# Grouping the fp32r and the bf16 passes of three-pass matrix products

## Chip, cores and metric

The kernel is one program on the 8 cores of one Trainium2 chip. Its time is the device time of the slowest core, in microseconds (us); cores 0 to 3 are one die, cores 4 to 7 the other.

## What is computed

One inference step of a two-layer encoder, over a prompt of 2048 rows (T = 16 tiles of 128) and 16 rows for each of eight samples, width D = 1024. Layer 0 mixes tokens by RWKV-7, layer 1 by windowed attention over a shared K/V. Cut to what matters here:

```python
# layer 0
xr, xw, xk, xv, xa, xg = (x + dx * mu[j] for j in range(6))
r, k, v = xr @ w_in[0], xk @ w_in[1], xv @ w_in[2]
gate = silu(xg @ w_in[3])
...                                     # decay, in-context rates, scan over time
out = ((o + bonus) * gate) @ w_out
# layer 1
qg = x @ w_in                           # q and gate
out = (attention(q, k, v) * silu(gate)) @ w_out
# after each mixer
x = layer_norm(ALPHA * x + out)
x = x + sigmoid(x @ ple_w_gate) * (p @ ple_w_proj)
```

## The kernel before

The kernel runs in stages, each with its own buffers and semaphores, and each ended by all engines: **a1** (keys, decay and rates of layer 0, 17 tiles on every core, 34 half-tile units), **a2** (values and gate of the core's own tiles), **a3** (the scan, 17 tiles; its values for the T - OWN - HALO = 13 leading tiles are computed inside it), **out0** (output product, layer norm, embedding gate, K/V), **b** (attention), **out1** (as out0, for layer 1). A core owns OWN = 2 tiles of the prompt and one halo tile.

The products `k`, `v`, the gates, `q`, both output products and `x @ ple_w_gate` are made of three passes. An operand is cut into a high part of reduced mantissa (dtype float32r, shown by the profile as f32), a low part that holds the rest (float32r), and a rough bf16 copy; a weight into a high float32r part and a low bf16 part. For each of NB = 8 blocks of 128 rows the kernel issues high x w_high, low x w_high, rough x w_low, all summed in one PSUM bank of 128x512 (24 matmuls for a whole product). Each matmul loads 128x128 stationary weights of its own (the PEld records). In most products the activations are stationary and 512 columns of the weight stream past; in `q_block` it is the other way round, with 272 columns.

The order of issue around these is written out by hand. `gemm_of_parts` (L745) makes the whole products: L756 is the high pass, L757 the low, L758 the rough. In a1 `unit` (L435) calls it between a wait for POOL's low part and the two L451/L452 matmuls, followed by transposes of the unit before (`turn_out`, L432), the second low-rank products (L420, L422) and, in the last tiles, the plain fp32 product L209. ACT copies the product out (`ks`, L536) and a long chain on DVE follows, which ends in `kh` (L709), for which the transposes wait. In the first tile of a1 and a2 the product also takes `before(j)`, a wait for the cut of the weights' block pair j // 2 (`wait_for_block`, L801), ahead of block j's three matmuls.

In a3 `values` (L1444) issues one block's three matmuls (L1453, L1454, L1455) as one unit of work; a planner (`plan`, L1459) spreads the 16 units of a tile (two halves of eight blocks) over slots 9 to 22 of the 24 between the steps of a triangular inversion whose matmuls are f16 with 64 moving columns (L1335, L1345, L1347). In b `gate_piece` (L2358) issues two blocks at a time between attention steps, and `q_block` (L2343) a whole product. Stages out0 and out1 call `gemm_of_parts` at L2040 and L2055.

Whole products on a core: 34 in a1, 16 in a2, 16 in out0, 12 in out1, 78 in all; 208 `values` units (26 half-tiles) in a3; 8 of 272 columns and 24 pieces of two blocks in b.

Of the kernel before, what the change touches and what calls it, by code (L numbers as in the profile page):

```python
# [39 lines left out]
NB = D // P  # L40
# [20 lines left out]
def wait(eng, sem, value):  # L61

    if value > 0:
        eng.wait_ge(sem, value)
# [7 lines left out]
def rows(t):  # L72
    return slice(t * P, t * P + P)
# [139 lines left out]
def phase_a1(nc, m, io, out_sems, arena):  # L213
# [5 lines left out]
    with ExitStack() as ctx:  # L219
# [181 lines left out]
        def _(pe):  # L401
# [33 lines left out]
            def unit(t, h):  # L435
                u = t * 2 + h
                if h == 1 and t < T:
                    lora(t + 1)
                pe.wait_ge(low_part_ready, t + 1)
                pe.wait_ge(rough_ready, t + 1)  # L440
                wait(pe, ks_ready, u)
                gemm_of_parts(nc, pk[:, :], parts[t % 2], (wk, wk_low), halves[h],
                              before=(lambda j: cuts.wait_for_block(pe, h, j)) if t == 0 else None).then_inc(k_filled, 1)
                pe.wait_ge(twl_ready, u + 1)
# [300 lines left out]
def gemm_of_parts(nc, out, x, w, cols, before=None):  # L745

    (high, low, rough), (w_high, w_low) = x, w
    n = w_high.shape[1]
    for j in range(n):
        if before:
            before(j)
        nc.tensor.matmul(out, high[:, j, :], w_high[:, j, cols], start=(j == 0), stop=False)  # L756
        nc.tensor.matmul(out, low[:, j, :], w_high[:, j, cols], start=False, stop=False)  # L757
        last = nc.tensor.matmul(out, rough[:, j, :], w_low[:, j, cols], start=False, stop=(j == n - 1))  # L758
    return last

# [268 lines left out]
def phase_a3(nc, m, io, out_sems, arena, wv, wv_low, place, w_out):  # L1029
# [13 lines left out]
    with ExitStack() as ctx:  # L1043
        def sb(name, shape, dtype=F32):
            return ctx.enter_context(nc.sbuf_tensor("a3_" + name, shape, dtype))
# [41 lines left out]
        mix_high = nc.alloc_sbuf_tensor_at("a3_mix_high", [P, NB, P], FP22, offset=place)  # L1087
        place = nc.sbuf_base
        mix = sb("mix", [P, NB, P])
        mix_low = nc.alloc_sbuf_tensor_at("a3_mix_low", [P, NB, P], FP22, offset=place)  # L1090
        mix_rough = sb("mix_rough", [P, NB, P], BF16)
# [203 lines left out]
        def _(pe):  # L1295
# [148 lines left out]
            def values(t, h, j):  # L1444

                if j == 0:
                    if h == 0:
                        pe.wait_ge(low_part_ready, t + 1)
                        pe.wait_ge(rough_ready, t + 1)

                    wait(pe, state_sum, t * 4)
                out, cols = pch[h][:, :], slice(h * HALF, (h + 1) * HALF)
                nc.tensor.matmul(out, mix_high[:, j, :], wv[:, j, cols], start=(j == 0), stop=False)  # L1453
                nc.tensor.matmul(out, mix_low[:, j, :], wv[:, j, cols], start=False, stop=False)  # L1454
                last = nc.tensor.matmul(out, mix_rough[:, j, :], wv_low[:, j, cols], start=False, stop=(j == NB - 1))  # L1455
                if j == NB - 1:
                    last.then_inc(v_filled, 1)

# [353 lines left out]
class Uses:  # L1812
# [5 lines left out]
    def before(self, t, what):  # L1818
        return sum(len(self.order(i)) for i in range(t)) + self.order(t).index(what)
# [391 lines left out]
def head_of(i, c):  # L2211

    return i // 2 * 4 + c * 2 + i % 2


def phase_b(nc, m, io, arena, w_out):
# [10 lines left out]
    with ExitStack() as ctx:  # L2227
# [52 lines left out]
        def turned(t, i):  # L2280

            return FIRST + t * PAIRS + i + 1

        def keys_of(t):

            return (KV, KV - 1) if t == N - 1 else (t, t + 1)

        wv = io["b_w_in"][0].rearrange("(j p) n -> p j n", p=P)
# [44 lines left out]
        @block.tensor  # L2333
        def _(pe):
            def turn(pieces, value):
                i = (value - 1) % 2

                wait(pe, turn_taken, value - 2)
                for src, col in pieces:
                    last = nc.tensor.transpose(pturn[i][:, col:col + P], src, m["ident"])  # L2340
                last.then_inc(turn_filled, 1)

            def q_block(i):  # L2343

                if i % HB == 0:
                    cuts.wait_for(pe, i // HB)
                bank = (pq, pg)[i % 2]

                wait(pe, q_ready, i - 1)
                high, low, rough = (a[:, :, 0:USED] for a in xT)  # L2350
                cols = slice(i * P, (i + 1) * P)
                for j in range(NB):
                    nc.tensor.matmul(bank[:, 0:USED], wq[:, j, cols], high[:, j, :], start=(j == 0), stop=False)
                    nc.tensor.matmul(bank[:, 0:USED], wq[:, j, cols], low[:, j, :], start=False, stop=False)
                    last = nc.tensor.matmul(bank[:, 0:USED], wq_low[:, j, cols], rough[:, j, :], start=False, stop=(j == NB - 1))
                last.then_inc(q_filled, 1)

            def gate_piece(t, i):  # L2358
                h, first = i // HB, i % HB * 2
                if first == 0:  # L2360
                    if t == 0:
                        cuts.wait_for(pe, 2 + h)

                    wait(pe, gate_ready, t * 2 + h)
                high, low, rough = (a[:, :, rows(t)] for a in xT)
                for j in (first, first + 1):
                    nc.tensor.matmul(pg[:, :], high[:, j, :], wg[:, j, halves[h]], start=(j == 0), stop=False)
                    nc.tensor.matmul(pg[:, :], low[:, j, :], wg[:, j, halves[h]], start=False, stop=False)
                    last = nc.tensor.matmul(pg[:, :], rough[:, j, :], wg_low[:, j, halves[h]], start=False, stop=(j == NB - 1))
                if j == NB - 1:  # L2370
                    last.then_inc(gate_filled, 1)

            def scores(t, i):

                wait(pe, s_ready, t * 2 * PAIRS + (i * 2 - 2))
                if t == 0 and i == 0:
                    pe.wait_ge(q_ready, NB)
                    pe.wait_ge(q_zeroed, 1)
                if t == N - 1 and i == 0:
                    pe.wait_ge(cache_loaded, 48)  # L2380
                half = slice(i % 2 * HD, (i % 2 + 1) * HD)
                for c in range(2):
                    for k, tile in enumerate(keys_of(t)):
                        last = nc.tensor.matmul(ps[i % 2][:, (c * 2 + k) * P:(c * 2 + k + 1) * P], qT[half, i // 2 * 2 + c, rows(t)],
                                                kT[tile][half, i // 2, :], start=True, stop=True)
                last.then_inc(s_filled, 1)

            def weighted(t, i):
                if i % HB == 0:

                    wait(pe, o_ready, t * 2 + (i // HB - 1))
                pe.wait_ge(turn_taken, turned(t, i))
                for c in range(2):
                    col = head_of(i, c) % HH * HD
                    for k, tile in enumerate(keys_of(t)):
                        last = nc.tensor.matmul(po[i // HB][:, col:col + HD], pT[i % 2][:, c * 2 + k, :],
                                                v[tile][:, i // 2 * HD:(i // 2 + 1) * HD], start=(k == 0), stop=(k == 1))
                last.then_inc(pv_filled, 1)

            def step(t):  # L2400
                for i in range(PAIRS + 2):
                    if i < PAIRS:
                        scores(t, i)
                    if 1 <= i <= PAIRS:
                        n = i - 1
                        pe.wait_ge(e_ready, t * 2 * PAIRS + (n * 2 + 2))
                        turn([(s[n % 2][:, c, k * P:(k + 1) * P], (c * 2 + k) * P) for c in range(2) for k in range(2)], turned(t, n))
                    if 2 <= i:
                        weighted(t, i - 2)
                    if i < PAIRS:  # L2410
                        gate_piece(t, i)

            count = 0
            for t in range(N):
                pe.wait_ge(x_loaded[t], 16)
                for i in range(2):
                    count += 1
                    turn([(x[t][:, (i * HB + j) * P:(i * HB + j + 1) * P], j * P) for j in range(HB)], count)
            for tile in range(KV):
                pe.wait_ge(kv_loaded[tile], 48)  # L2420
                for i in range(2):
                    count += 1
                    turn([(kd[tile][:, 2 * i + g, :, :].rearrange("n c d -> n (c d)"), g * P) for g in range(2)], count)
            pe.wait_ge(turn_taken, FIRST)
            pe.wait_ge(rough_ready, N)
            for i in range(NB):
                q_block(i)
            for t in range(N):
                step(t)
# [257 lines left out]
```

## Time and profile before

| | us |
|---|---|
| device times of three runs | 2149.52, 2253.1, 2151.2 |
| their median | 2151.2 |
| span of the profiled execution (core 7) | 2144.7 |
| median less that span | 6.5 |
| spans of the eight cores | 2119.6 to 2144.7 |
| TensorE matmul busy | 1850.3 (86% of the span) |
| VectorE busy | 1243.2 (58%) |

The span runs from the first to the last instruction of the slowest core; a device time has some microseconds around it. The profiled execution's page gives the span alone, so the 6.5 us between it and the median of the three runs stands for what lies around it. Records of matmuls overlap: a matmul's duration includes its pipeline, and the distance from one start to the next is what the engine spends on it.

### The profile page before, as it was taken

What the parts mean: (1) busy time and instruction counts of PE and PEld (TensorE: products, weight loads), DVE (VectorE), ACT (ScalarE), POOL (GpSimd) and SP (SyncE); (2) the same over time, 40 slices, a digit from 0 to 9 for tenths busy, and PEclk for the clock granted to TensorE, in tenths of its full rate; (3) what the DMA queues carried; (4) which work ended last, traced back from release to release, by engine and by line L of the source; (5) the groups of instructions that cost most, each with busy time, mean ns of one, the idle gap of its engine ahead of it and who ended that gap; (6) DMA issues with size and microseconds to landing.
All of it is one profiled execution on the core that took longest, in us unless ns stands there. A gap on an engine that the chain in (4) does not pass through costs nothing. (4 is left out here: it accounts for less than half of the span.)

```text
span 2144.7 us, 34427 instructions; the slowest of 8 cores (2119.6 to 2144.7 us)
## 1 busy us (share of the span) xinstructions
PE 1850.3 (86%) x13668; PEld 1348.2 (63%) x13668; DVE 1243.2 (58%) x1985; ACT 906.4 (42%) x1513; POOL 601.1 (28%) x425
## 2 busy tenths in 40 slices
PE   6888898899679499999999999888888599589788
PEld 4555565555345377778777777787777355377544
DVE  6988788877585555565556655645514442245342
ACT  5776676655352244443344444422202232344231
POOL 4444444433244332233223232213201032100010
PEclk8988888899889799999999999998865799698789
DMA  5423222255561622333333322425223620532141
GB/s 168 153 104 114 99 107 104 105 198 173 178 234 70 138 70 71 93 76 71 80 80 74 86 70 61 103 72 138 86 87 108 224 76 20 169 107 69 36 156 34
DMA packets 171675, 228.50 MB, mean 107 GB/s; under 512 B 55942, under 2 KB 96678, under 8 KB 171516
## 3 DMA queue, kind: packets, MB, share of 16 engines
q1 hardware_dynamic: 171516, 226.29, 35.4%
q8 instruction: 110, 1.80, 0.4%
q14 instruction: 49, 0.40, 0.1%
HBM read 164.38 MB, written 61.88 MB: 105 GB/s over the span
## 5 line engine op out<-in xcount | busy, mean ns | idle before, releaser
L1522 ACT CAST a_tu<-a_pm 128x512 f16<-128x512 f32 x198 | 116.8, 590 | 339.7 <-PE a_pu L1347 339.7
L1657 DVE TENSOR_TENSOR a_sc<-a_psc,masks 128x512 f32<-128x512 f32 x136 | 92.3, 689 | 184.7 <-PE a_psc L1307 178.2
L1601 POOL TENSOR_TENSOR a_sc<-a_sc,masks 128x512 f32<-128x512 f32 x68 | 99.4, 1462 | 334.4 <-DVE a_sc L1657 334.4
L756 PE MATMUL a_pk<-a_wk,a_mix_high 128*128 128x512 f32 x272 | 156.5, 575 | 0.0
L1696 DVE TENSOR_TENSOR a_mp<-a_pm,masks 128x512 f16<-128x512 f32 x198 | 129.9, 683 | 45.8 <-PE a_pm L1335 45.6
L1345 PE MATMUL a_pm<-a_tu,a_mp 128*128 128x64 f16 x1584 | 121.6, 194 | 19.5 <-DVE a_mp L1696 18.4
L1345 PEld LDWEIGHTS a_pm<-a_tu,a_mp 128*128 128x128 f16 x1584 | 108.4, 99 | 32.7 <-DVE a_mp L1696 31.4
L1347 PE MATMUL a_pu<-a_mp,a_tu 128*128 128x64 f16 x1584 | 121.1, 194 | 0.0
L1522 ACT CAST a_tu<-a_pu 128x512 f16<-128x512 f32 x198 | 118.5, 598 | 0.0
L1864 POOL TENSOR_TENSOR out_z<-out_z,out_par 128x1024 f32<-128x1024 f32 x7 | 16.6, 2369 | 353.2 <-DVE out_z L1859 353.2
L1453 PE MATMUL a_pch<-wv,a_mix_high 128*128 128x512 f32 x208 | 107.7, 518 | 7.6 <-issue 7.0
L1347 PEld LDWEIGHTS a_pu<-a_mp,a_tu 128*128 128x128 f16 x1584 | 102.4, 98 | 14.8 <-issue 0.6
L1305 PE MATMUL a_psc<-a_bd_b,a_fac_a 128*128 128x256 f32 x272 | 91.2, 418 | 22.9 <-DMA a_bd_a<-factors 21.2
L757 PE MATMUL a_pk<-a_wk,a_mix_low 128*128 128x512 f32 x272 | 108.5, 399 | 0.0
L758 PE MATMUL a_pk<-a_wk_low,a_mix_rough 128*128 128x512 bf16 x272 | 107.2, 394 | 0.0
L517 ACT COPY a_stage<-a_pout 128x512 f32<-128x512 f32 x110 | 63.3, 582 | 69.2 <-PE a_pout L432 68.6
L1710 DVE TENSOR_TENSOR a_ufin<-a_psc,a_tu 128x512 f32<-128x512 f32 x68 | 47.0, 692 | 75.2 <-PE a_psc L1375 75.2
L591 POOL TENSOR_TENSOR a_tw<-a_tw,a_one 128x512 f32<-128x512 f32 x34 | 38.5, 1133 | 170.2 <-ACT a_tw L493 170.2
L1335 PEld LDWEIGHTS a_pm<-a_tu,a_na 128*128 128x128 f16 x1584 | 71.1, 99 | 23.8 <-ACT a_tu L1522 6.8
L1382 PE MATMUL a_pch<-a_tok,a_sc 128*128 128x64 f32 (+1 forms) x544 | 85.2, 284 | 0.0
L1609 POOL TENSOR_TENSOR a_n_low<-a_sc,a_na 128x512 f16<-128x512 f32 x68 | 79.8, 1204 | 16.4 <-PE a_pm L1363 16.4
L1454 PE MATMUL a_pch<-wv,a_mix_low 128*128 128x512 f32 x208 | 82.6, 397 | 0.0
(352 smaller groups left out, 5388.4 us busy)
## 6 DMA issues: line engine op xcount, KB each, us to landing
factors<-a_stage SPq DMA_DIRECT2D x110, 256.0 KB, 2.3
a_wr<-in_a_w_in SPq DMA_DIRECT2D x8, 2048.0 KB, 8.9
a_xs<-in_x_tiles SPq DMA_DIRECT2D x21, 516.0 KB, 4.1
tok_b<-a_bh SPq DMA_DIRECT2D x34, 256.0 KB, 2.1
tok_k<-a_kh SPq DMA_DIRECT2D x34, 256.0 KB, 2.1
a_fac_a<-factors SPq DMA_DIRECT2D x17, 512.0 KB, 4.2
a_bd_b<-factors SPq DMA_DIRECT2D x34, 256.0 KB, 4.5
a_fac_k<-factors SPq DMA_DIRECT2D x17, 512.0 KB, 6.6
```

The lines of the kernel that those rows point to most:

```text
L756: nc.tensor.matmul(out, high[:, j, :], w_high[:, j, cols], start=(j == 0), stop=False)
L757: nc.tensor.matmul(out, low[:, j, :], w_high[:, j, cols], start=False, stop=False)
L758: last = nc.tensor.matmul(out, rough[:, j, :], w_low[:, j, cols], start=False, stop=(j == n - 1))
L1305: nc.tensor.matmul(out[:, 0:2 * P], fac_a[t % 2][:, j, :], bd_b[:, j, :, :].rearrange("p e t -> p (e t)"), start=True, stop=True)
L1345: nc.tensor.matmul(pm[g][:, cols].rearrange("p (n c) -> p n c", c=b), mp[l][:, h, :], half_cols(tu_t[:, h, 0, :], b, 0), start=True, stop= ...
L1347: last = nc.tensor.matmul(pu[g][:, cols].rearrange("p (n c) -> p n c", c=b), tu_t[:, h, 0, :], half_cols(mp[l][:, h, :], b, 1), start=True ...
L1382: last = nc.tensor.matmul(pch[j // 4][:, cols], lhsT(h), rhs[0:keys(c), h * HD:(h + 1) * HD], start=False, stop=(i == len(n) - 1))
L1453: nc.tensor.matmul(out, mix_high[:, j, :], wv[:, j, cols], start=(j == 0), stop=False)
L1522: last = nc.scalar.copy(half_cols(tu[t % 2][:, group[g], i, :], b, i), src)
L1601: nc.gpsimd.tensor_tensor(a, a, m["ident"].unsqueeze(1).to_broadcast([P, 4, P]), ALU.subtract).then_inc(nega_ready, 1)
L1657: nc.vector.tensor_tensor(sc[:, 0:2 + t % 2:1 + t % 2, 2 * j:2 * j + 2, :], psc[j % 2][:, :].rearrange("p (i e c) -> p i e c", i=2, e=2), ...
L1696: nc.vector.tensor_tensor(half_cols(mp[l][:, group[g], :], b, 1), pm[g][:, :].rearrange("p (h n c) -> p h n c", h=HH, c=b), mask, ALU.mult ...
```

## The change

Only the order of matmuls within a product changes; their number, operands and waits stay. The rough passes of all blocks follow the high and low passes of all blocks. In a3 the 24 passes of a half-tile are put in that order and dealt out three to a unit, as before. In b's gate the grouping is within a piece of two blocks.

```diff
@@ gemm_of_parts
             before(j)
         nc.tensor.matmul(out, high[:, j, :], w_high[:, j, cols], start=(j == 0), stop=False)
         nc.tensor.matmul(out, low[:, j, :], w_high[:, j, cols], start=False, stop=False)
+    for j in range(n):
         last = nc.tensor.matmul(out, rough[:, j, :], w_low[:, j, cols], start=False, stop=(j == n - 1))
     return last
@@ values (a3)
                 out, cols = pch[h][:, :], slice(h * HALF, (h + 1) * HALF)
-                nc.tensor.matmul(out, mix_high[:, j, :], wv[:, j, cols], start=(j == 0), stop=False)
-                nc.tensor.matmul(out, mix_low[:, j, :], wv[:, j, cols], start=False, stop=False)
-                last = nc.tensor.matmul(out, mix_rough[:, j, :], wv_low[:, j, cols], start=False, stop=(j == NB - 1))
+                passes = [(mix, wv, k) for k in range(NB) for mix in (mix_high, mix_low)] + [(mix_rough, wv_low, k) for k in range(NB)]
+                for i in range(3 * j, 3 * j + 3):
+                    mix, weight, k = passes[i]
+                    last = nc.tensor.matmul(out, mix[:, k, :], weight[:, k, cols], start=(i == 0), stop=(i == 3 * NB - 1))
@@ q_block (b)
                     nc.tensor.matmul(bank[:, 0:USED], wq[:, j, cols], low[:, j, :], start=False, stop=False)
+                for j in range(NB):
                     last = nc.tensor.matmul(bank[:, 0:USED], wq_low[:, j, cols], rough[:, j, :], start=False, stop=(j == NB - 1))
@@ gate_piece (b)
                     nc.tensor.matmul(pg[:, :], low[:, j, :], wg[:, j, halves[h]], start=False, stop=False)
+                for j in (first, first + 1):
                     last = nc.tensor.matmul(pg[:, :], rough[:, j, :], wg_low[:, j, halves[h]], start=False, stop=(j == NB - 1))
```

## Rows read from the trace of the kernel before

**Rows 1.** The page's busy time, and spans of the fastest and the slowest core.
```profile
PE 1850.3 (86%) x13668; PEld 1348.2 (63%) x13668; DVE 1243.2 (58%) x1985; ACT 906.4 (42%) x1513; POOL 601.1 (28%) x425
core 2: 2119.6 us, clock 0.907
core 7: 2144.7 us, clock 0.895
```

**Rows 2.** Busy time by stage, core 7: stretch, length, engines, PEclk, DMA share, GB/s.
```profile
24.00:410.00 386.00, 339.33 (x1499) 225.90 (x1498) 326.24 (x439) 263.56 (x411) 168.68 (x103) 0.85 0.31 111
410.00:570.00 160.00, 147.90 (x582) 83.37 (x581) 116.07 (x182) 85.63 (x140) 57.22 (x38) 0.96 0.54 181
...
599.00:690.00 91.00, 86.59 (x362) 48.89 (x362) 63.69 (x97) 35.66 (x42) 47.82 (x68) 0.97 0.40 139
...
717.00:1466.00 749.00, 695.31 (x8135) 574.00 (x8134) 439.86 (x766) 292.32 (x534) 226.85 (x157) 0.98 0.35 83
...
1680.00:1846.00 166.00, 148.91 (x569) 81.50 (x568) 57.00 (x100) 48.03 (x67) 37.82 (x16) 0.94 0.29 97
1846.00:2036.00 190.00, 152.08 (x856) 116.54 (x856) 83.75 (x154) 81.25 (x179) 0.84 (x1) 0.80 0.32 98
2036.00:2144.70 108.70, 90.13 (x360) 51.21 (x360) 38.64 (x56) 30.20 (x39) 14.22 (x6) 0.91 0.31 98
```

**Rows 3.** Waits of PE and DVE, a1, 100 to 410 us: total, times, longest.
```profile
PE a_pout L432 <- DVE a_kh L709: 28.4, 11, 2.8
PE a_pincl L451 <- POOL a_tw_low L595: 7.7, 10, 0.8
...
DVE a_kku L661 <- ACT a_ks L536: 14.3, 10, 1.8
```

**Rows 4.** Timeline inside one product of a1: start, us, engine, line, operands.
```profile
200.40 0.39 PE L758 MATMUL a_pk<-a_wk_low,a_mix_rough 128*128 128x512 bf16 x1
...
200.63 0.19 PEld L757 LDWEIGHTS a_pk<-a_wk,a_mix_low 128*128 128x128 f32 x1
200.86 0.40 PE L757 MATMUL a_pk<-a_wk,a_mix_low 128*128 128x512 f32 x1
201.09 0.10 PEld L758 LDWEIGHTS a_pk<-a_wk_low,a_mix_rough 128*128 128x128 bf16 x1 [0.27 <-issue]
...
203.18 0.39 PE L758 MATMUL a_pk<-a_wk_low,a_mix_rough 128*128 128x512 bf16 x1
```

**Rows 5.** Timeline, a3: six f16 matmuls in a row, the first and the last.
```profile
819.83 0.22 PE L1363 MATMUL a_pu<-a_tu,a_n_low 128*128 128x128 f16 x1
...
820.11 0.22 PE L1362 MATMUL a_pu<-a_tu,a_na 128*128 128x128 f16 x1
```

**Rows 6.** Timeline, out0: two neighbouring weight loads of the plain fp32 product.
```profile
1762.09 0.19 PEld L209 LDWEIGHTS out_pkv<-out_w_kv,out_cT 128*128 128x128 f32 x1 [0.24 <-issue]
1762.52 0.19 PEld L209 LDWEIGHTS out_pkv<-out_w_kv,out_cT 128*128 128x128 f32 x1 [0.24 <-issue]
```

**Rows 7.** Timeline, a3: one `values` unit between f16 steps.
```profile
765.39 0.19 PEld L1453 LDWEIGHTS a_pch<-wv,a_mix_high 128*128 128x128 f32 x1
...
765.50 0.19 PEld L1454 LDWEIGHTS a_pch<-wv,a_mix_low 128*128 128x128 f32 x1
...
765.98 0.40 PEld L1335 LDWEIGHTS a_pm<-a_tu,a_na 128*128 128x128 f16 x5
766.20 0.28 PE L1335 MATMUL a_pm<-a_tu,a_na 128*128 128x64 f16 x4
```

**Rows 8.** Waits of PE, first tile of a2.
```profile
PE a_pg L756 <- DVE a_wg_low L796: 3.0, 2, 1.7
```

**Rows 9.** Busy time of two tiles of a1, columns as in Rows 2.
```profile
219.00:249.50 30.50, 26.89 (x117) 18.13 (x116) 25.11 (x35) 20.30 (x33) 12.90 (x9) 0.83 0.29 104
280.70:308.00 27.30, 23.74 (x117) 15.58 (x117) 23.04 (x31) 17.97 (x29) 11.21 (x8) 0.94 0.31 112
```

## The prediction

> **What bounds the kernel.** I read the page first: TensorE is busy 86% of the span and no other engine over 58% [rows 1], but that is an average over stages. So next the busy time by stage [rows 2]. In a2, in a1's last tiles, in a3's first 13 tiles and in out0, TensorE is busy for 90% and more, and the next engine for at most 73%: there the order of matmuls sets the time. In a1 from 24 to 410 us TensorE has 339 us and VectorE 326 us of 386 us: two engines share the bound. The waits of that stretch say how. TensorE waits 28.4 us, mostly once a tile, for the end of VectorE's chain (`kh`), and 7.7 us, once a tile, for POOL's `tw_low`, right behind the product of one of the two units; VectorE waits 14.3 us, once a tile, for the copied product `ks` [rows 3]. So of a tile's two products one stands on the loop (VectorE waits for it) and the other is followed by a wait that swallows what it saves. The spans differ by 25 us between cores that do the same work, the longer one with a lower mean clock [rows 1]: the slowest core's clock is part of the time.
>
> **What a pass costs now.** The timeline of one product shows it at full clock [rows 4]. Start to start, four blocks of three passes take 203.18 - 200.40 = 2.78 us, 0.695 us a block. A fp32r weight load begins as soon as the matmul ahead of it streams, so it marks that moment: the low pass's load begins at 200.63, its matmul at 200.86. That is 0.23 us for the high pass. The rough pass's load is not pulled ahead; it begins at 201.09, when the low pass is through, 0.23 us on. The rest, 0.695 - 0.46 = 0.235 us, is the rough pass together with the change of kind. What would a 16-bit pass cost behind another of its kind? Six f16 matmuls of 128 columns start 0.28 us apart over five steps, 0.056 us each, weight loads included [rows 5]; 128 columns at 2.4 GHz are 0.053, so the surplus is under 3 ns, and 512 columns come to 0.216 us. One row has it directly for 512 columns: behind the rough pass of a `values` unit the next load starts at 765.98 and its matmul at 766.20, 0.22 us [rows 7].
>
> **The change, term by term.** No instruction is added or removed, no wait moves to another engine, no DMA moves.
>
> *Whole products.* Before: 8 x 0.695 = 5.56 us. After: 16 fp32r passes, 8 rough ones, one change of kind in place of eight. Seven times the rough pass falls from 0.235 (0.231, if the fp32r pass is 0.232 before rounding) to 0.216: 15 to 19 ns each, I take 17, 0.12 us a product. The bounds: nothing, if the 0.23 of an fp32r pass inside a long row becomes 0.24; and 8 x 0.695 - 24 x 0.216 = 0.38 us if the fp32r passes too fall to the rate of the 16-bit ones. No fp32r row of more than two is in the trace; the nearest long row is plain fp32, whose loads start 0.43 us apart for two sweeps of 512 columns [rows 6], so there the load hides in every step. That is why I take 0.23 to stay.
>
> *a1:* 14 tiles up to 425 us, one product each on the loop: 14 x 0.12 = 1.7 us; the other product's gain goes into POOL's wait. In the last tiles TensorE hardly waits (148 of 160 us busy, rows 2), so 8 x 0.12 = 1.0 us.
>
> *a2:* 12 products of tiles 1 to 3 back to back: 1.4 us. In the first tile the weights arrive in pieces of two blocks, and TensorE waits for them [rows 8]. `before` now stands ahead of the fp32r passes alone, so after the last piece there are 4 fp32r and 8 rough passes (2.65 us), not 6 passes (1.4 us). The third product is so exposed, but a wait of 1.7 us for the fourth product's first piece covers it. In the fourth the wait is ahead of its third piece: 12 passes then become 16, 0.8 us more. Net 0.6 us gained. In a1's first tile nothing waits for pieces.
>
> *a3:* a half-tile's eight units become five of three fp32r passes, one mixed, two of three rough passes. A unit takes 0.81 us today, from its first load (765.39) to the next f16 matmul (766.20) [rows 7]; 0.11 us of that is the first fp32r load, which the short f16 matmul ahead does not hide (765.39 to 765.50). A rough-only unit behind f16 needs 0.03 + 3 x 0.216 = 0.68: 0.13 us gained. Behind a plain fp32 matmul (three of the four rough-only units of a tile) the load was hidden already: about 0.04 us gained. An fp32r-only unit ends with the change to the f16 step and saves none: 0.017 us lost. Per tile: 0.13 + 3 x 0.04 + 2 x 0.016 - 8 x 0.017 = 0.15 us, over 13 tiles 1.9 us, all on the path (695 of 749 us busy, rows 2).
>
> *out0, out1:* 28 products, 3.3 us; the first ones of each stage sit in a chain product, norm, transposes, where they count fully, and some others ahead of waits; I take 2.8 us.
>
> *b:* eight products of 272 columns and 24 pieces with one change of kind less each: 56 + 24 changes at 0.017 = 1.4 us, of which I take 0.9, as TensorE is only 80% busy there [rows 2].
>
> Sum: 1.7 + 1.0 + 0.6 + 1.9 + 2.8 + 0.9 = 8.9 us. The profiled span of 2144.7 becomes 2135.8; with the 6.5 us between span and median, 2142 us.
>
> **Rivals.** *Forecast (0.62):* 2133 to 2149; the changes of kind go, at 10 to 25 ns each, and TensorE's stages carry them over.
>
> *The fp32r passes too reach the 16-bit rate (0.12).* Then the 14 to 16 ns over 0.216 belong to neighbouring bf16 loads and vanish in a long row. 0.38 us a product: 78 x 0.38 = 30 us, of which three quarters are on the path, 22; a3's units 208 x 3 x 0.015 = 9; b 3. Together 34 us: 2117. Against it: the high pass, between two fp32r loads, shows 0.23 already [rows 4].
>
> By the Trainium skill (TensorE: Matmul & The Clock Gate, "Back-to-back issue gap") any pass of N columns takes N / 2.4 + 2.5 ns warm, 216 ns for 512, whatever its type, which is this rival's world. The f16 row agrees with it (56 ns at 128 columns); the fp32r rows, at 230, do not.
>
> *Nothing to gain (0.13).* The 0.235 is the rough pass itself, or what TensorE saves goes into waits as in a1. 2151.
>
> *The clock (0.08).* In a1 TensorE's gap before the transposes is followed by a stretch at half clock in most tiles: a tile with it takes 30.5 us at a mean clock of 0.83, one with less of it 27.3 us at 0.94 [rows 9]. A faster TensorE in a loop that VectorE half bounds waits longer, and can fall to half clock in the tiles that now escape, or once more in b. Each such tile costs 3.2 us, so three to five on the slowest core give 2152 to 2160. It can as well go the other way, which widens the range below.
>
> *Slower: fp32r loads in a long row are not hidden (0.05).* Two in a row are all the trace shows. If from the third on each waited for its load (0.11 us, rows 7), a product would be 14 x 0.11 = 1.5 us longer; 62 products' worth on the path, 95 us, and 130 units of a3, 14 us: about 2250. It turns the sign once an fp32r pass in a long row costs 9 ns more than the 0.23 now (0.12 / 14), and passes 2% at 50 ns more. The plain fp32 row speaks against it [rows 6].
>
> By the Trainium skill (same page, "Step-by-step: what each phase is for") TensorE pulls a weight load ahead of matmuls in flight when it goes to the background buffer, whatever the run's length; that speaks against this rival, and the rough pass's load, which starts only at 201.09, shows that it does not hold across a change of kind.
>
> **Numbers.** Predicted 2142, the forecast's. From 2149 down the forecast holds 0.62; the range is stretched up over "nothing to gain" and most of the clock's cases to 2158, and down to 2125, for a gain per change of up to 25 ns and a few a1 tiles that escape half clock; it leaves out the array-rate and the exposed-load case. About 2% (43 us) is what a measurement of this kernel can tell from no change. Faster by over that: 0.05 (the array-rate rival with luck in the clock). Slower: 0.05. Within: 0.90.
>
> **What the profile after would show.** In a product the fp32r starts stand 0.23 apart in all of the first 16 passes, with the loads hidden; the rough ones 0.216; one PEld idle gap before the first rough load in place of eight; first pass to next instruction 5.44 instead of 5.56 us. In a1 TensorE's wait for `tw_low` grows by 0.1 us a tile and `ks` wait of VectorE shrinks by as much. Rough-only units of a3 at 0.68 us behind f16. I am wrong in size if fp32r starts stand at 0.216 or over 0.24 apart, and wrong in kind if rough passes stay at 0.23 without a change of kind between them.

## The result, and the profile after

| | before | after |
|---|---|---|
| median of the runs, us | 2151.5 | 2130.6 |
| ratio, after to before | | 0.9905 (95%: 0.9887 to 0.9922) |
| span of the profiled execution, slowest core | 2144.7 | 2127.1 |
| spans of the eight cores | 2119.6 to 2144.7 | 2104.6 to 2127.1 |

The change made the kernel 0.95% faster, 20.9 us, where 9 us were forecast: the right sign and inside the range, but more than twice the size. A second comparison with more runs (below) gave 0.9941 (0.9918 to 0.9965), 13 us. In some executions the cores of one die run at a lower granted clock and the time is longer (2253.1 us before, 2256.0 after); the medians include those runs and the ratios leave them out, so that the first ratio rests on three runs of each kernel.

The page's busy line and the slowest core, as in [rows 1]:

```profile
PE 1816.9 (85%) x13587; PEld 1391.9 (65%) x13668; DVE 1241.3 (58%) x1985; ACT 906.4 (43%) x1513; POOL 602.6 (28%) x425
core 6: 2127.1 us, clock 0.900
```

VectorE's work is what it was; TensorE's busy time fell by 33 us. That figure must not be read as time saved: in a1 a high pass, whose record begins early when a rough pass is ahead of it, had a mean record of 575 ns and now has 411 ns. What a pass costs is the distance between starts. Here is one whole product of a2 in the changed kernel, with the columns of [rows 4]:

```profile
641.85 0.58 PE L756 MATMUL a_pg<-a_wg,a_mix_g_high 128*128 128x512 f32 x1
642.27 0.39 PE L757 MATMUL a_pg<-a_wg,a_mix_g_low 128*128 128x512 f32 x1
642.50 0.39 PE L756 MATMUL a_pg<-a_wg,a_mix_g_high 128*128 128x512 f32 x1
...
643.88 0.39 PE L756 MATMUL a_pg<-a_wg,a_mix_g_high 128*128 128x512 f32 x1
...
645.47 0.39 PE L757 MATMUL a_pg<-a_wg,a_mix_g_low 128*128 128x512 f32 x1
645.70 1.90 PE L759 MATMUL a_pg<-a_wg_low,a_mix_g_rough 128*128 128x512 bf16 x8
647.25 0.58 PE L756 MATMUL a_pv<-wv,a_mix_v_high 128*128 128x512 f32 x1
```

From the first pass to the next product's first: 647.25 - 641.85 = 5.40 us, against 8 x 0.695 = 5.56 before [rows 4]. From 642.27 to 643.88 seven fp32r passes take 1.61 us, 0.230 each; from 643.88 to 645.47 another seven take 1.59, 0.227. The eight rough passes and the return to fp32r fill 645.70 to 647.25, 1.55 us where eight at 0.216 would be 1.73: a high pass's record starts early by 0.18, behind a rough pass, as it did before. The weight loads of the fp32r row, of which the slower rival was afraid, start with the matmul ahead and are hidden:

```profile
642.27 0.19 PEld L756 LDWEIGHTS a_pg<-a_wg,a_mix_g_high 128*128 128x128 f32 x1
642.50 0.19 PEld L757 LDWEIGHTS a_pg<-a_wg,a_mix_g_low 128*128 128x128 f32 x1
642.73 0.19 PEld L756 LDWEIGHTS a_pg<-a_wg,a_mix_g_high 128*128 128x128 f32 x1
```

In a3 two of the new units, a rough-only one between f16 steps (first three rows, weight loads and matmuls) and an fp32r-only one (last three):

```profile
764.08 0.34 PEld L1457 LDWEIGHTS a_pch<-wv_low,a_mix_rough 128*128 128x128 bf16 x3
764.11 0.81 PE L1457 MATMUL a_pch<-wv_low,a_mix_rough 128*128 128x512 bf16 x3
764.75 0.31 PE L1336 MATMUL a_pm<-a_tu,a_na 128*128 128x64 f16 x5
...
769.31 0.19 PEld L1457 LDWEIGHTS a_pch<-wv,a_mix_high 128*128 128x128 f32 x1
769.55 0.39 PE L1457 MATMUL a_pch<-wv,a_mix_high 128*128 128x512 f32 x1
770.01 0.20 PE L1346 MATMUL a_pm<-a_tu,a_mp 128*128 128x64 f16 x1
```

The rough-only unit takes 764.75 - 764.08 = 0.67 us from its first load to the next f16 matmul, against 0.81 for a mixed one [rows 7].

The waits of a1, 100 to 410 us, as in [rows 3]:

```profile
PE a_pout L432 <- DVE a_kh L709: 27.8, 10, 2.8
PE a_pincl L451 <- POOL a_tw_low L595: 9.1, 10, 0.9
DVE a_kku L661 <- ACT a_ks L536: 10.2, 8, 1.6
```

As the prediction said, the wait for `tw_low` grew (7.7 to 9.1 us) and VectorE's for `ks` shrank (14.3 to 10.2, in 8 occurrences for 10). These rows are of two different cores, the slowest of each execution; over all eight cores the two waits are 7.0 to 7.8 and 7.8 to 15.6 us before, and 9.1 to 12.0 (one core 3.7) and 3.1 to 10.3 after.

**Where the time went.** One core's stages are no measure, since cores with the same work differ by 25 us. So I took for each stage the median over the cores, with TensorE's first matmul of the stage as its start, and how much of the stage the records show at half clock. "Two profiles" pools the two executions of either kernel (16 cores).

| stage | before, first profile | after, first profile | before, two profiles | after, two profiles | forecast |
|---|---|---|---|---|---|
| a1, first 14 tiles | 434.8 | 431.4 | 435.1 | 430.0 | -1.7 |
| a1, rest | 167.4 | 167.2 | 167.4 | 168.4 | -1.0 |
| a2 | 117.1 | 116.6 | 117.3 | 116.9 | -0.6 |
| a3 to its last value | 632.9 | 629.8 | 633.1 | 629.8 | -1.9 |
| a3, rest | 326.2 | 326.0 | 326.8 | 325.9 | 0 |
| out0 | 171.3 | 169.0 | 171.3 | 169.2 | } -2.8 |
| out1 | 102.6 | 100.7 | 102.8 | 100.8 | } |
| b | 180.4 | 174.2 | 178.8 | 174.2 | -0.9 |
| half clock in b | 58 | 45 | 53 | 48 | |
| whole span | 2135.9 | 2117.5 | 2133.5 | 2121.1 | -8.9 |

In the first pair of profiles the largest fall is in b, 6.2 us where 0.9 was forecast, together with 13 us less of half clock. That was the first thing to settle.

Two rows of the table show less than they seem to. The fall in a1's first 14 tiles is within chance: e1 and e3 below, in which a1 is as before, have 430.7 and 431.5 us there. And in a2 the forecast's 0.6 us is met by luck. Its 12 products behind the first tile gained, 61.0 us from the first to the last of them before and 59.3 after, but the first tile, where the weights arrive in pieces, went from 28.7 to 31.4 us (31.0 in the second profile), 2.3 to 2.7 us for the 0.8 forecast. The fp32r passes now reach a piece earlier than it is there: the tile's second product, which the forecast left out, takes 6.50 us for 5.47, and the fourth 8.10 for 7.07 (medians over the cores, first profiles). The waits for pieces in that tile, as in [rows 8], on the changed kernel's core 7:

```profile
PE a_pg L756 <- DVE a_wg_low L797: 3.4, 3, 2.1
```

There are three of them where [rows 8] has two. Over all profiles but those of e6 and e7 the whole stage has the same mean with the products grouped and not grouped, 117.0 us.

### The profile page after: what moved, and what is told of

The parts are those of the page before. It is cut to its first block and busy times, and to the rows that moved or that the text cites. A ratio compares the mean times of both kernels' runs of the same rounds, so it can differ in the third digit from the quotient of the medians.

```text
span 2127.1 us, 34346 instructions; the slowest of 8 cores (2104.6 to 2127.1 us)
## 1 busy us (share of the span) xinstructions
PE 1816.9 (85%) x13587; PEld 1391.9 (65%) x13668; DVE 1241.3 (58%) x1985; ACT 906.4 (43%) x1513; POOL 602.6 (28%) x425
## 5 line engine op out<-in xcount | busy, mean ns | idle before, releaser
L1659 DVE TENSOR_TENSOR a_sc<-a_psc,masks 128x512 f32<-128x512 f32 x136 | 92.4, 690 | 181.5 <-PE a_psc L1308 172.5
L1603 POOL TENSOR_TENSOR a_sc<-a_sc,masks 128x512 f32<-128x512 f32 x68 | 99.3, 1461 | 325.9 <-DVE a_sc L1659 325.9
L756 PE MATMUL a_pk<-a_wk,a_mix_high 128*128 128x512 f32 x272 | 111.9, 411 | 1.5 <-POOL a_mix_low L600 1.5
L1457 PE MATMUL a_pch<-wv,a_mix_high 128*128 128x512 f32 x208 | 92.4, 444 | 7.6 <-issue 7.0
L595 POOL TENSOR_TENSOR a_tw_low<-a_tw,a_tw_high 128x512 fp32r<-128x512 f32 x34 | 57.6, 1694 | 93.9 <-ACT a_tw_high L502 93.9
```

Of the source, the lines that this page charges most:

```text
L1457: last = nc.tensor.matmul(out, mix[:, k, :], weight[:, k, cols], start=(i == 0), stop=(i == 3 * NB - 1))
L1603: nc.gpsimd.tensor_tensor(a, a, m["ident"].unsqueeze(1).to_broadcast([P, 4, P]), ALU.subtract).then_inc(nega_ready, 1)
L1659: nc.vector.tensor_tensor(sc[:, 0:2 + t % 2:1 + t % 2, 2 * j:2 * j + 2, :], psc[j % 2][:, :].rearrange("p (i e c) -> p i e c", i=2, e=2), ...
```

## The experiments

"Ratio" is to the kernel before, in runs on the same chip, with its 95% interval.

**The parts alone (e1, e2, e3), and the kernel before again (e0).** The edits are the diff's own parts: `q_block` and `gate_piece`; `gemm_of_parts`; `values`.

> The grouping in stage b alone (q_block and gate_piece). Theory A (the surplus of 12 us over the forecast sits in b, whose median over the cores fell from 180.4 to 174.2 us with 13 us less half clock): this alone gives 5 to 8 us, b at 173 to 176 us at 42 to 48 us of half clock. Rival R (half clock in b is chance from core to core and run to run): this gives 0.5 to 2 us and b stays spread over 174 to 189 us.

> The grouping in gemm_of_parts alone (78 whole products of a1, a2, out0, out1). By the two traces a whole product in a back-to-back row takes 5.395 us in place of 5.547, so 0.15 us each: 8 to 10 us if three quarters are on the path. Theory A expects stage b unchanged at 178 to 182 us; rival R expects b anywhere from 174 to 182 although nothing in it is changed.

> The grouping in a3's values alone. The prediction's term was 1.9 us; the median of a3's first 13 tiles fell by 3.1 us from before to after. Both theories: 2 to 4 us in that stage and nothing elsewhere but chance.

> The kernel before once more, unchanged, for a second profile of all cores. Theory A: stage b again at a median of 178 to 182 us with 55 us or more of half clock. Rival R: the median moves by 3 us or more without any change, towards 175.

| | median, us | ratio | b: median over cores, us (half clock) |
|---|---|---|---|
| kernel before, beside them | 2145.6 | | |
| e1, attention only | 2142.9 | 0.9990 (0.9967 to 1.0013) | 172.5 (45) |
| e2, products only | 2136.1 | 0.9960 (0.9936 to 0.9984) | 175.5 (49) |
| e3, values only | 2141.3 | 0.9993 (0.9966 to 1.0019) | 179.6 (64) |
| e0, before again | 2149.5 | 1.0004 (0.9980 to 1.0028) | 174.4 (47) |

e0 changes nothing, and b moved from 180.4 to 174.4 us. Theory A, that the surplus sits in b, falls, although e1 taken alone has b where theory A had it (172.5 us, 45 at half clock, for 173 to 176 at 42 to 48); the rival, chance in b's half clock, stands. The spread is inside one execution too. These are two cores of the kernel before, over stage b, columns as in [rows 2]:

```profile
1852.60:2041.60 189.00, 154.04 (x864) 118.09 (x864) 85.14 (x156) 83.57 (x183) 0.84 (x1) 0.80 0.34 105
...
1852.70:2027.50 174.80, 141.06 (x865) 108.32 (x865) 85.15 (x156) 83.77 (x183) 0.84 (x1) 0.87 0.36 112
```

Core 7 (first) takes 189.0 us at a mean granted clock of 0.80, core 5 174.8 us at 0.87, with the same instructions: the first prediction's sum was made against a core that had drawn the longest b of eight. Of the kernels run, those with b unchanged (before, e0, e2, e3 and e8 below) have b at 174.4 to 180.4, 177 on the mean; those with b grouped (after, e1, e4 to e7, e9, e10) at 172.5 to 177.6, 175.6 on the mean. So some 1.5 us of the 6.2 belong to the change, if that.

Only e2's effect is clear of noise by itself, 8.5 us. By their ratios the parts give 2.1, 8.5 and 1.5 us, 12 together. e3's stage is surer than its total: a3 to its last value took 629.0 us against 633.1, 4 us.

**The change again (e4), and its order in a3 improved (e5).** e4 is the changed kernel. e5's edit:

```diff
-                passes = [(mix, wv, k) for k in range(NB) for mix in (mix_high, mix_low)] + [(mix_rough, wv_low, k) for k in range(NB)]
+                fine = [(mix, wv, k) for k in range(NB) for mix in (mix_high, mix_low)]
+                rough = [(mix_rough, wv_low, k) for k in range(NB)]
+                order = ("fff", "fff", "fff", "rrr", "fff", "rrf", "fff", "rrr") if h == 0 else ("fff", "fff", "rrr", "fff", "fff", "rrr", "fff", "frr")
+                passes = [(fine if kind == "f" else rough).pop(0) for kind in "".join(order)]
```

> The changed kernel once more, with more runs and beside the kernel before. The three parts alone gave 2.1, 8.5 and 1.5 us, 12 us together. Theory S (the parts add up; the first comparison's 21 us held some 8 us of chance in which cores fall to half clock): ratio 0.993 to 0.996, 9 to 15 us. Rival I (the parts help one another): 18 to 23 us again, ratio 0.989 to 0.992.

> The changed kernel with a3's rough-only units moved to the places behind f16 matmuls (order of kinds by unit: first half fff fff fff rrr fff rrf fff rrr, second half fff fff rrr fff fff rrr fff frr). An fp32r-only unit behind f16 pays 0.11 us for its first load and a rough-only one 0.03; behind plain fp32 both loads are hidden. Theory P (the price of a unit is its neighbours' kinds): 0.33 us a tile, 3 to 5 us less in a3's first 13 tiles than the changed kernel's 629.8 us, and as much in the whole. Rival (only the number of changes of kind counts): no gain or 0.5 us lost, since there are two more changes of kind in a half-tile.

e4: 2141.3 against 2152.9 us, ratio 0.9941 (0.9918 to 0.9965). 0.59% is 12.7 us, the 12 of the parts added up, as theory S said; rival I's 0.989 to 0.992 is met only by the edge of the interval, and as two of the three parts are within noise, the sum is a weak proof that the parts don't help one another. The first comparison's 20.9 us and this 12.7 are the same change; their intervals just meet at 0.992.

e5: 2133.2 us, ratio 0.9918 (0.9887 to 0.9950), and a3 to its last value at 626.2 us against 629.8 (e4: 630.1). 3.6 us for moving the same 24 passes among the same 8 units: theory P holds, and the rival (fewer changes of kind is all) falls, for e5 has more of them. A unit's price is what its first load finds ahead of it.

**Smaller groups (e6) and another order inside the fp32r row (e7).** In `gemm_of_parts`, e6:

```diff
-    for j in range(n):
-        if before:
...
+    for first in range(0, n, 2):
+        for j in (first, first + 1):
+            if before:
+                before(j)
+            nc.tensor.matmul(out, high[:, j, :], w_high[:, j, cols], start=(j == 0), stop=False)
+            nc.tensor.matmul(out, low[:, j, :], w_high[:, j, cols], start=False, stop=False)
+        for j in (first, first + 1):
+            last = nc.tensor.matmul(out, rough[:, j, :], w_low[:, j, cols], start=False, stop=(j == n - 1))
```

and e7 has three loops over j: high, low, rough.

> gemm_of_parts in four groups of two blocks (4 fp32r, 2 rough passes, four times over). In the changed kernel the fp32r starts in a row stand 225, 230, 236, 229, 232, 231 and then 226 to 227 ns apart. Theory T (an fp32r pass is slower for its first six or so in a row after another kind and then settles): rows of four never settle, passes stay at 225 to 236, a product in a2 takes 5.47 to 5.50 us. Rival L (each change of kind costs the same 22 ns, (5.547 - 5.395) / 7): 5.395 + 3 x 0.022 = 5.46 us.

> gemm_of_parts with all high passes, then all low ones, then the rough ones, so that the moving weight differs in every fp32r pass and the two that share it are eight passes apart. Theory T: the row of 16 fp32r passes settles as before, 5.39 to 5.40 us a product. Rival M (the pass that reads the same moving columns again is the cheap one): starts stay at 230 or more, 5.44 us or more.

One group of four fp32r and two rough passes of e6, and the start of the next (a2, core 4):

```profile
653.09 0.58 PE L757 MATMUL a_pg<-a_wg,a_mix_g_high 128*128 128x512 f32 x1
653.51 0.40 PE L758 MATMUL a_pg<-a_wg,a_mix_g_low 128*128 128x512 f32 x1
653.74 0.39 PE L757 MATMUL a_pg<-a_wg,a_mix_g_high 128*128 128x512 f32 x1
653.97 0.39 PE L758 MATMUL a_pg<-a_wg,a_mix_g_low 128*128 128x512 f32 x1
654.20 0.61 PE L760 MATMUL a_pg<-a_wg_low,a_mix_g_rough 128*128 128x512 bf16 x2
654.46 0.58 PE L757 MATMUL a_pg<-a_wg,a_mix_g_high 128*128 128x512 f32 x1
```

Six passes take 654.46 - 653.09 = 1.37 us here, and a2's later back-to-back products 5.467 us. But core 4, the slowest, is the exception. On the other seven cores these products take 5.493 us, as core 4's own did before a stretch at a granted clock of 0.81. One of their groups, and the start of the next (core 3):

```profile
652.92 0.58 PE L757 MATMUL a_pv<-wv,a_mix_v_high 128*128 128x512 f32 x1
653.34 0.39 PE L758 MATMUL a_pv<-wv,a_mix_v_low 128*128 128x512 f32 x1
653.57 0.40 PE L757 MATMUL a_pv<-wv,a_mix_v_high 128*128 128x512 f32 x1
653.80 0.40 PE L758 MATMUL a_pv<-wv,a_mix_v_low 128*128 128x512 f32 x1
654.04 0.60 PE L760 MATMUL a_pv<-wv_low,a_mix_v_rough 128*128 128x512 bf16 x2
654.30 0.58 PE L757 MATMUL a_pg<-a_wg,a_mix_g_high 128*128 128x512 f32 x1
```

Here the starts stand 0.23, 0.23 and 0.24 apart, and on core 4 0.23 three times. Why one kernel has the two spacings stays open: cores 5 to 7 had stretches at 0.81 as well and came back to 5.493.

With 5.547 us for eight groups, 5.493 for four and 5.394 for one, going from eight to four saves 0.054 us, 14 ns a change of kind, and from four to one 0.099 us, 33 ns a change. That is no line: theory T (5.47 to 5.50) holds, and rival L (5.46), by which each change costs the same, falls; only core 4 comes near it. Rows of four fp32r passes don't settle, and the larger part of the gain comes with the long row.

e7's product, all high, all low, all rough (core 6), as the timeline merges it:

```profile
682.67 2.19 PE L756 MATMUL a_pg<-a_wg,a_mix_g_high 128*128 128x512 f32 x8
684.69 1.98 PE L758 MATMUL a_pg<-a_wg,a_mix_g_low 128*128 128x512 f32 x8
686.51 1.90 PE L760 MATMUL a_pg<-a_wg_low,a_mix_g_rough 128*128 128x512 bf16 x7
688.06 0.81 PE L756 MATMUL a_pv<-wv,a_mix_v_high 128*128 128x512 f32 x2
```

688.06 - 682.67 = 5.39 us, and the eight low passes take 1.82 us, 0.227 each, though every one streams other columns than the one ahead. Rival M falls: which pass shares its moving weight does not matter. The single times of e6 and e7 (2148.1 and 2146.0 us) tell nothing.

**The clock in a1 (e8, e9, e10).** The prediction's clock rival said that TensorE's gap before the transposes brings a stretch at half clock. To test it, that gap is filled: ahead of the wait for `kh`, once a tile, 11 extra matmuls on constants into PSUM that a1's first 13 tiles don't use. Nothing reads what they write. e8 is the kernel before with this edit, e9 the changed kernel, e10 e5's.

```diff
                 turns = list(groups(prev[0])) if u > 0 else []
+                if h == 0 and t > 0 and not full(t):
+                    for j in range(11):
+                        nc.tensor.matmul(pr[:, :], wk_low[:, j % NB, 0:P], wk_low[:, j % NB, 0:HALF], start=True, stop=True)
                 for g in turns[:2]:
```

> The kernel before with 11 extra bf16 matmuls of 512 columns (2.4 us) on constant data into an unused PSUM bank, once a tile in the first 13 tiles of a1, where TensorE waits 2.85 us for VectorE's kh. Theory G (that gap is what sends the clock to half in a1, and the tile's 30.5 us in place of 24 to 27 is the price): half clock in a1's first 14 tiles falls from 125 us to under 60, and the stage from 435 to 400 us or less. Rival D (VectorE's chain sets the tile, or half clock comes from somewhere else): the stage stays within 5 us of 435, or grows by up to 30 us because the extra matmuls stand in the path.

> The changed kernel with the same filler. Theory G: as e8, and against e8 the grouping is worth 9 to 15 us with less scatter from run to run. Theory S (true worth 12 to 13 us): this lands 10 to 15 us under e8. If the first comparison's 21 us was the true worth: 18 us or more under e8.

> Filler, grouping and a3's rough-only units behind f16 matmuls together: 3 to 5 us under e9; the fastest of all if theory G holds (2085 to 2105 us), about e5's time if it does not.

| | median, us | ratio to before (2153.2) | a1, first 14 tiles (half clock) |
|---|---|---|---|
| e8, before + filler | 2122.8 | 0.9865 (0.9830 to 0.9900) | 409.4 (32) |
| e9, after + filler | 2116.2 | 0.9821 (0.9785 to 0.9857) | 409.9 (34) |
| e10, e5 + filler | 2111.5 | 0.9807 (0.9776 to 0.9837) | 410.0 (36) |

Core 6 in a1, the kernel before (first row) and e8 (second), columns as in [rows 2]:

```profile
30.00:430.00 400.00, 350.65 (x1529) 232.47 (x1529) 337.48 (x460) 271.29 (x425) 171.89 (x106) 0.85 0.31 110
...
30.00:400.00 370.00, 330.50 (x1625) 207.07 (x1651) 330.76 (x454) 270.21 (x421) 165.70 (x105) 0.97 0.34 120
```

And e8's waits there, 100 to 400 us:

```profile
PE a_pout L432 <- DVE a_kh L712: 23.1, 21, 2.9
PE a_pincl L451 <- POOL a_tw_low L598: 8.0, 10, 0.8
```

132 matmuls more (11 in each of 12 tiles), and the stage is 26 us shorter. The granted clock goes from 0.85 to 0.97, half clock from some 125 to 32 us, the median tile from 30.2 to 27.6. Rival D, by which the stage stays within 5 us or grows, falls, and theory G holds in kind. In size it missed: 409 us, not 400 or less. TensorE still waits some 23 us for `kh`, now in 21 pieces, while VectorE is busy for 331 of 370 us, so I take VectorE's chain to be the bound then; that is argued and not tested.

With a1 so steadied the grouping is worth 0.9865 - 0.9821 = 0.44%, 9.5 us by the ratios and 6.5 by the medians, under the 10 to 15 that theory S expected. The two intervals overlap, but of the twelve runs only e9's slowest (2120.4 us) lies above e8's fastest (2119.4). a1 itself keeps none of it (409.4 and 409.9). e10 is the fastest kernel of the study, 1.9% under the one before; against e9 its interval overlaps, but its a3 stage is again shorter, 626.1 against 628.6 us. The 2085 to 2105 us expected for it were not reached.

## Why the prediction was wrong in size

*Right:* that TensorE bounds most stages, and that passes of one kind in a row take less time than alternating ones. The rough pass fell to 0.216 us, as worked out from 128-column f16 rows. The fp32r loads stay hidden, so the exposed-load rival is out, and the fp32r passes settle at 0.227 and not at 0.216, so the array-rate rival is out. (The formula N / 2.4 + 2.5 ns "whatever its type", on which that rival leans, fits the bf16 passes here and not the fp32r ones; "whatever its type" was my reading.) A rough-only unit of a3 behind f16 takes 0.67 us for the 0.68 forecast. The waits of a1 moved as described, one product of a tile into POOL's wait; that a1 got shorter by the forecast 2.7 us in sum is not shown. It has 600.6 us on the mean of before, e0, e1 and e3 and 599.3 on that of after, e2, e4 and e5, with up to 4.6 us between kernels that have the same a1.

*The product's gain was too low, because of the step "I take 0.23 to stay".* I took 17 ns a change from [rows 4], 0.12 us a product, with the fp32r passes at 0.23 in all 16 places. Measured, a2's products fell from 5.547 to 5.394, 0.153 us, and the fp32r passes stand 0.227 apart from the eighth on (rows above; in e7 too). If a change costs the 14 ns that eight groups to four show (e6), seven of them are 0.094 us, less than I took, and 0.059 us come from the long row, which the sum put at nothing. The split is an estimate from those three products; the 0.153 is measured. On 78 products 0.033 more would be 2.6 us.

*a3 was mis-sized:* 1.9 us forecast, 3.3 to 4 measured (633.1 to 629.8, and 629.0 in e3). I charged each slot with an fp32r-only unit 0.017 us for the change to the f16 step behind it. That is the step that failed: from the matmul ahead to the f16 step behind, the eight such slots of a tile took 9.17 us before and 9.17 after. The rough-only unit behind f16 gained 0.13 (0.811 to 0.678), the three behind plain fp32 0.050 to 0.055 each (0.812 to 0.757 twice, 0.913 to 0.863) where I took 0.04, and the two mixed ones 0.03 together, as forecast. A tile's 14 slots with values passes went from 14.57 to 14.25 us (means over the cores and 13 tiles), 0.32 us a tile and 4.1 us in 13. In e5 they take 14.00.

*out0 and out1* gave 4.1 us for 2.8. 28 products at 0.153 are 4.3 us, so nearly all of it is on the path, where I took 2.8 of 3.3.

*a2's 0.6 us was luck:* the 12 products gained 0.153 each, and the first tile lost 2.3 to 2.7 us for 0.8.

Priced so, a1 3.4 (with the forecast's share, not seen in its stage), a2 0, a3 3.3 to 4, out0 and out1 4.1, b 1.5, the sum is some 12 to 13 us. That is e1 + e2 + e3 (12), e4 (12.7) and near e8 to e9 (6.5 to 9.5).

*The rest is probably the clock.* The first comparison's other 8 us have no term in the change: e0 moved b by 6 us with no edit. I put the clock's part at zero in the sum and priced it as a rival only on the slower side, with the faster one as a reason for a wider range; it came on the faster one. And the sum was taken off the span of core 7, which had drawn the longest b of eight. What is shown is that b's half clock moves by itself this much. That just this made the first comparison larger than the second (and not, say, a difference between two chips, or the three runs) is argued and not shown.

By the Trainium skill (TensorE: Matmul & The Clock Gate, "Loop structure matters more than you think") the loop nest decides whether matmuls stay warm: they do when they follow one another back to back, and go to the lower clock over a long wait between them. e8 agrees in kind, at 26 us in a1 for one gap a tile, of up to 2.8 us [rows 3], that it filled in part.

## What to carry to other kernels

A product of 16 float32r and 8 bf16 matmuls of 512 columns takes 5.547 us in eight groups, 5.493 in four and 5.394 in one, so group passes of one kind, and in long rows: half the grouping gave a third of the gain. Where a matmul waits for operands that arrive in pieces, look at what the new order reaches too early. Where short 16-bit matmuls stand around, put the passes behind them whose weight load is short. Before explaining a gain of 1% on eight cores, run the kernel before once more and compare stage medians over all cores: the slowest core's clock alone moves the time by as much. And if one engine waits in a loop that another bounds, look what its clock does in the rest of the loop before looking at anything smaller: 11 useless matmuls a tile gave more than twice what the grouping did (1.35% against 0.59%).

## What the runs showed of the hardware

Under a granted clock of 0.81, in a stretch of a2 of e5 (core 6), the fp32r passes lose their surplus:

```profile
651.00:653.00 2.00, 2.00 (x9) 1.69 (x8) 2.00 (x6) 1.34 (x2) 1.73 (x4) 0.81 0.85 231
...
651.27 0.43 PE L757 MATMUL a_pv<-wv,a_mix_v_low 128*128 128x512 f32 x1
...
652.84 0.43 PE L757 MATMUL a_pv<-wv,a_mix_v_low 128*128 128x512 f32 x1
```

Six passes take 652.84 - 651.27 = 1.57 us, 0.262 each, and 512 columns at 0.81 x 2.4 GHz are 0.263. At full clock 512 columns are 0.213 and the pass takes 0.227. At half clock they stand 0.427 apart (e6, core 4, first product of a2), and 512 columns at 1.2 GHz are 0.427. So the surplus is no fixed cost per pass: of these three it shows only at the full clock. What it is stays open.

A plain fp32 matmul hides the weight load of a bf16 one behind it, while an fp32r matmul does not: the bf16 load behind a low pass starts only when that pass is through [rows 4]. The changed kernel shows the first case (core 6, a3): the unit's first rough load starts at 774.84 with the last L1317 matmul, and its matmul 0.10 us later.

```profile
774.84 0.42 PEld L1457 LDWEIGHTS a_pch<-wv_low,a_mix_rough 128*128 128x128 bf16 x3
...
774.94 0.81 PE L1457 MATMUL a_pch<-wv_low,a_mix_rough 128*128 128x512 bf16 x3
```
